# Attention scores from 64-row operands instead of zero-padded 128-row ones

**Trace summary.** The page is one execution under the profiler, slowest core; times in us unless marked ns, Lnnn a source line. Parts: engine busy times, 40 slices in busy tenths (PEclk is TensorE's granted clock), DMA queues, the critical chain, the costliest instruction groups (busy, mean ns, idle before and its releaser), DMA issues.

```text
span 1480.8 us, 19644 instructions
## 1 busy us (share of the span) xinstructions
PE 1328.3 (90%) x6536; PEld 1062.2 (72%) x6536; DVE 920.4 (62%) x1396; ACT 681.1 (46%) x1070; POOL 146.6 (10%) x215
## 2 busy tenths in 40 slices
PE   3699999999998999999989971999999999999962
PEld 0579888888885666888878861777777777777730
DVE  5411111111016776656668867899999999999948
ACT  0411111121126666861020111788888888888822
POOL 0000000000001111210000000111111111111055
PEclk9899999999999999999999985999999999999987
DMA  9401022133229541002453365969961656196163
GB/s 343 167 29 58 29 58 57 52 105 107 92 93 339 208 178 58 2 30 87 127 194 110 118 253 213 357 219 395 398 249 56 226 196 257 57 366 232 68 217 138
DMA packets 115057, 241.99 MB, mean 163 GB/s; under 512 B 15877, under 2 KB 45317, under 8 KB 112953
## 3 DMA queue, kind: packets, MB, share of 16 engines
q1 hardware_dynamic: 98408, 195.99, 37.3%
q0 software_dynamic: 6192, 22.55, 4.5%
q10 hardware_dynamic: 10400, 22.71, 4.0%
HBM read 198.16 MB, written 43.06 MB: 163 GB/s over the span
## 4 chain that ended last, share of the span: by engine, by line
PE 82%; DVE 10%; DMA 4%; ACT 2%; issue 2%; ACTq 0%; DVEq 0%; POOLq 0%; SPq 0%; POOL 0%
PE ps L1381 18%; PE ps L1383 18%; PE ps L1382 18%; PE ps L1449 4%; PE ps L1633 4%; PE ps L1637 3%; PE ps L1634 3%; PE ps L1512 2%; PE ps L1472 2%; PE ps L1434 2%; DMA A<-in_ada_w_dram 1%; DVE hh L1297 1%; PE ps L1623 1%; PE ps L1354 1%; PE ps L1558 1%
## 5 line engine op out<-in xcount | busy, mean ns | idle before, releaser
L1278 DVE TENSOR_TENSOR RL<-EXP,RH 128x1024 fp32r<-128x1024 f32 x312 | 367.5, 1218 | 9.3 <-ACT RH L839 7.1
L839 ACT CAST RH<-EXP 128x1024 fp32r x312 | 325.3, 1051 | 76.7 <-PE ps L1637 38.3
L949 DVE TENSOR_TENSOR WL<-WR,WH 128x2048 fp32r<-128x2048 f32 x21 | 48.1, 2290 | 241.0 <-ACT WH L713 241.0
L1381 PE MATMUL ps<-hTh,WH 128*128 128x512 f32 x480 | 187.9, 392 | 6.5 <-ACT hraw L721 6.5
L1382 PE MATMUL ps<-hTh,WL 128*128 128x512 f32 x480 | 187.6, 391 | 0.0
L1383 PE MATMUL ps<-hTl,WH 128*128 128x512 f32 x480 | 187.5, 391 | 0.0
L1381 PE MATMUL ps<-RH,xTh 128*128 128x512 f32 x416 | 162.7, 391 | 3.9 <-DVE RL L1278 3.9
L1383 PE MATMUL ps<-RL,xTh 128*128 128x512 f32 x416 | 162.5, 391 | 0.0
L1382 PE MATMUL ps<-RH,xTl 128*128 128x512 f32 x416 | 162.4, 390 | 0.0
L1381 PEld LDWEIGHTS ps<-hTh,WH 128*128 128x128 f32 x480 | 90.7, 189 | 25.6 <-ACT hraw L721 6.7
L1382 PEld LDWEIGHTS ps<-hTh,WL 128*128 128x128 f32 x480 | 90.7, 189 | 18.8
(11 more groups left out here) (296 smaller groups left out, 2266.3 us busy)
## 6 DMA issues: line engine op xcount, KB each, us to landing
EXP<-in_exp_w_dram SPq DMA_DIRECT2D x45, 2048.0 KB, 11.5
A<-in_ada_w_dram SPq DMA_DIRECT2D x8, 2048.0 KB, 10.0
WR<-in_w_in_dram SPq DMA_DIRECT2D x15, 1024.0 KB, 5.6
expert_rows<-ysb ACTq DMA_DIRECT2D x26, 512.0 KB, 4.6
gates<-gst ACTq DMA_DIRECT2D x32, 256.0 KB, 2.0
A<-in_ada_w_dram SPq DMA_DIRECT2D x8, 1024.0 KB, 10.6
expert_rows<-zero1k SPq DMA_DIRECT2D x4, 2048.0 KB, 18.0
gin<-gates SPq DMA_DIRECT2D x32, 256.0 KB, 2.9
```

The costliest lines, as they stand in the source:

```text
L839: nc.scalar.copy(RH[ch % 4][:, :], EXP[:, bass.ds(off + ch * 1024, 1024)]).then_inc(chunk_hi, 1)
L949: v.tensor_tensor(WL[ci % 2][:, :], WR[ci % 2][:, :], WH[ci % 2][:, :].bitcast(F32), ALU.subtract).then_inc(w_lo, 1)
L1278: v.tensor_tensor(RL[ch % 4][:, :], EXP[:, bass.ds(off + ch * 1024, 1024)], RH[ch % 4][:, :].bitcast(F32), ALU.subtract).then_inc(chunk_lo, 1)
L1381: mm(out_, lh, rh, start=first, stop=False)
```

**Timings so far.**

| what | value |
|---|---|
| time, median of 3 runs | 1485.4 us (1483.41 to 1487.79) |
| span of the profiled execution | 1480.8 us |
| busy, TensorE products (PE) | 1328.3 us, 90% |
| busy, weight loads (PEld) | 1062.2 us, 72% |
| busy, VectorE (DVE) | 920.4 us, 62% |
| busy, ScalarE (ACT) | 681.1 us, 46% |
| busy, GpSimd (POOL) | 146.6 us, 10% |
| chain of waits: score products of branch A (L1449) | 4% of the span |
| chain of waits: score products of branch B (L1434) | among the smaller rows |

**Reference program.**

```python
# branch A: 4 heads, 2 maps each, 64 channels a map, 1024 positions, blocks of 128 queries
for i in range(S // Q_BLOCK):
    q0 = i * Q_BLOCK
    kend = q0 + Q_BLOCK
    logits = jnp.einsum('bhmqd,bhmkd->bhmqk', q[:, :, :, q0:kend], k[:, :, :, :kend]) * scale
    logits = jnp.where(mask, logits + bias, -jnp.inf)
    p = jax.nn.softmax(logits, axis=-1)
    attn = p[:, :, 0] - lam_val * p[:, :, 1]
    outs.append(jnp.einsum('bhqk,bhkv->bhqv', attn, v[:, :, :kend]))
# branch B: 8 query heads over 2 key heads, 64 channels, a window of two chunks of 64
logits = jnp.einsum('bnqhgd,bnkhd->bnhgqk', qc, kband) * HD_B ** -0.5
p = jax.nn.softmax(jnp.concatenate([logits, sink], axis=-1), axis=-1)[..., :-1]
o = jnp.einsum('bnhgqk,bnkhd->bnqhgd', p, vband)
```

**Modification.** The padded query tile, its clearing and GpSimd's copies are removed. Each score product takes its 64 rows of the queries and the same 64 rows of the keys. In branch A the two maps' products are issued in turn for each stretch of 512 keys, after one wait for both logits of the unit ahead; in branch B one wait ahead of the unit takes the place of one ahead of each product.

```diff
-        qpad = at("qpad", 4, [P, 2, 2, P])
...
-            nc.gpsimd.memset(qpad[:, :, :, :], 0.0).then_inc(padz, 1)
-            pool.wait_ge(padz, 1)
...
-            for u in range(32):
-                h, i = u // NT, u % NT
-                if u >= 2:
-                    pool.wait_ge(scoreA, 2 * (u - 1))
-                for m in range(2):
-                    pool.wait_ge(*((padA, 2 * u + m) if u + m else (zero_set, 1)))
-                    nc.gpsimd.tensor_copy(qpad[64 * m:64 * m + 64, u % 2, m, :],
-                                          Qa[64 * m:64 * m + 64, h, i * P:(i + 1) * P]).then_inc(padA, 1)
...
             def scores_b(u):
-                i = u // 4
-                pe.wait_ge(padB, 2 * u + 2)
+                i, t = u // 4, u % 4
                 k0 = max(0, (i - 1) * P)
                 n = (i + 1) * P - k0
+                pe.wait_ge(*((logitB, 2 * (u - 2) + 2) if u >= 2 else (logitA, 64)))
                 for j in range(2):
-                    pe.wait_ge(*((logitB, 2 * (u - 2) + j + 1) if u >= 2 else (logitA, 64)))
                     b0 = (2 * (u % 2) + j) * BANK
-                    mm(ps[:, b0:b0 + n], qpad[:, u % 2, j, :], Kb[:, k0:k0 + n], start=True, stop=True).then_inc(scoreB, 1)
+                    rows = slice(64 * j, 64 * j + 64)
+                    mm(ps[:, b0:b0 + n], Qb[rows, t, i * P:(i + 1) * P], Kb[rows, k0:k0 + n], start=True, stop=True).then_inc(scoreB, 1)
...
-                    pe.wait_ge(padA, 2 * u + 2)
-                    for m in range(2):
-                        if u >= 1:
-                            pe.wait_ge(logitA, 2 * (u - 1) + m + 1)
-                        for c0 in range(0, n, 512):
-                            w = min(512, n - c0)
-                            last = mm(ps[:, 2 * m * BANK + c0:2 * m * BANK + c0 + w], qpad[:, u % 2, m, :], Ka[:, h, c0:c0 + w], start=True, stop=True)
-                        last.then_inc(scoreA, 1)
+                    if u >= 1:
+                        pe.wait_ge(logitA, 2 * u)
+                    for c0 in range(0, n, 512):
+                        w = min(512, n - c0)
+                        for m in range(2):
+                            rows = slice(64 * m, 64 * m + 64)
+                            last = mm(ps[:, 2 * m * BANK + c0:2 * m * BANK + c0 + w], Qa[rows, h, i * P:(i + 1) * P],
+                                      Ka[rows, h, c0:c0 + w], start=True, stop=True)
+                            if c0 + w == n:
+                                last.then_inc(scoreA, 1)
```

More of the change, by code:

```diff
@@ L252, in mixer_moe_kernel @@
         c_in, adab_in = sem("c_in"), sem("adab_in")
-        padz = sem("padz")
         silu_e, silu_v = sem("silu_e"), sem("silu_v")
@@ L264, in mixer_moe_kernel @@
         proj_mm, proj_v, proj_a = sem("proj_mm"), sem("proj_v"), sem("proj_a")
-        padA, scoreA, logitA, expA, attnA, trA, aT_ev, pvA, oA = (sem("padA"), sem("scoreA"), sem("logitA"), sem("expA"), sem("attnA"),
+        scoreA, logitA, expA, attnA, trA, aT_ev, pvA, oA = (sem("scoreA"), sem("logitA"), sem("expA"), sem("attnA"),
                                                     sem("trA"), sem("aT_ev"), sem("pvA"), sem("oA"))
-        padB, scoreB, logitB, expB, trB, bT_ev, pvB, oB = (sem("padB"), sem("scoreB"), sem("logitB"), sem("expB"), sem("trB"),
+        scoreB, logitB, expB, trB, bT_ev, pvB, oB = (sem("scoreB"), sem("logitB"), sem("expB"), sem("trB"),
                                              sem("bT_ev"), sem("pvB"), sem("oB"))
@@ L626, in _ @@
             nc.gpsimd.memset(zero1k[:, :], 0.0).then_inc(zero_set, 1)
-            for g in [x for x in range(NGRP) if groups[x][1] == "qa"][-2:]:
-                pool.wait_ge(proj_a if groups[g][3] == "a" else proj_v, taken(g))
-            for u in range(32):
-                h, i = u // NT, u % NT
-                if u >= 2:
-                    pool.wait_ge(scoreA, 2 * (u - 1))
-                for m in range(2):
-                    pool.wait_ge(*((padA, 2 * u + m) if u + m else (zero_set, 1)))
-                    nc.gpsimd.tensor_copy(qpad[64 * m:64 * m + 64, u % 2, m, :],
-                                          Qa[64 * m:64 * m + 64, h, i * P:(i + 1) * P]).then_inc(padA, 1)
[L637 to L641, removed]
-                for m in range(2):
-                    pool.wait_ge(*((padB, 2 * u + m) if u + m else (padA, 64)))
-                    nc.gpsimd.tensor_copy(qpad[64 * m:64 * m + 64, u % 2, m, :],
-                                          Qb[64 * m:64 * m + 64, t, i * P:(i + 1) * P]).then_inc(padB, 1)
             pool.wait_ge(tabs, 1)
```

**Forecast.** TensorE was taken to set the pace in both attention stages, with VectorE becoming branch A's limit at about 120 us. The sum was 1485.4 - 20 - 12 - 1 = 1452 us, range 1438 to 1473.

**Outcome.** Run time went down by 0.59%.

The changed kernel takes 1476.99 us (median of 6 runs, 1475.58 to 1479.75) beside 1485.17 us for the kernel before in the same comparison: ratio 0.9941, 95% interval 0.9924 to 0.9958. It is faster by about 8 us, not by 33. The profiled execution has a span of 1474.6 us beside 1480.8.

What follows compares the result with a forecast made beforehand.

Steps and rivals of the forecast that it cites:

- Half of the score time goes from TensorE: Both attention stages: the two maps' products overlap on upper and lower 64 rows; some 32 of about 65 us go in branch A.
- Branch A gives 20 us, down to a limit of about 120 set by VectorE: Branch A: VectorE's 102.6 us of work plus starting stalls and handoffs becomes the limit, so about 20 us rather than 32.
- Branch B gives 12 us, 14 less 2 for weight loads: Branch B: halving 32 scores of 0.87 us gives 14 us, less some 2 for weight loads showing at 256 columns.
- GpSimd's copies give 1 us: Attention stages: GpSimd's copies and the waits for them go too, worth perhaps 1 us.
- The way to the other side: Attention: no f32 row-group overlap, or shape changes stop TensorE; map 0's score starts later; near 1497 us; slower 0.07.
- What follows attention carries the saving through: Behind attention: the later stages wait for attention's end, so the saving should carry through to the total.

**Why the prediction was wrong.**

The direction was right; the size was not. Forecast were 33 us, 20 in branch A, 12 in branch B and 1 from GpSimd's copies; the measured gain is 8 us (1485.17 to 1476.99, ratio 0.9941).

- **Half of the score time goes from TensorE: right.** With both products of a pair put on the same 64 rows, a pair of 256 keys took 1.13 us; on the upper and lower 64 rows it took 0.70: the overlap is complete. In branch A the score products were busy for 43.5 us instead of 70.8, so 27 us went of the 32 counted on. The Trainium skill, TensorEngine Tiling (Array Packing), section Key Properties, says that different tiles can load weights and multiply in parallel; the trace agrees with those numbers.
- **Branch A gives 20 us, down to a limit of about 120 set by VectorE: wrong, and the largest miss.** It gave 5.6 us (141.7 to 136.1). VectorE never became the limit: it has the same 102.8 us of work and still waits 35.5 us for scores, where it waited 37.1. To overlap, the two maps' products are issued in turn, behind one wait for both logits of the unit ahead, so the first map lost its earlier start and VectorE and TensorE work more nearly one after the other: TensorE waited 11.8 us for logits ahead of the scores, where it had waited 0.8. With the padded operands kept and only this order and wait taken over, branch A grew from 141.7 to 150.7 us and the kernel from 1485.9 to 1497.08. With one 128-row product a unit, so without a change of shape, letting the scores start after the first map's logits took branch A from 137.9 to 129.1 us, but the granted clock rose in it too. In the changed kernel with a wait for each map the products started earlier and overlapped less, and the kernel took 1476.51 us, the same. So the order with its wait is a shown cause, at 9 us with padded operands; what it costs in the changed kernel was not measured by itself. Even at 129.1 us branch A stood about 7 us above the forecast, with VectorE waiting 29.2 us for scores and TensorE's transposes waiting 22.3 us for the maps that VectorE combines; that the order of TensorE's work is behind this is argued and was not tried. The shape changes cost nothing that shows in branch A: 137.9 us without them, 136.1 and 138.4 with them.
- **Branch B gives 12 us, 14 less 2 for weight loads: the term taken off was mis-sized.** Branch B gave 2.2 us (71.2 to 69.0). No row or run shows the 2 us. Each unit enters the 64-row shape for its scores and leaves it for transposes and value products, and in the regular stretch that costs TensorE 0.35 us of the 0.43 saved: a unit went from 2.19 to 2.11 us only. Three runs show it: with the product time of before but in the 64-row shape a unit took 2.54 us; with the short product time and no change of shape 1.76 us, just 0.43 under 2.19; with half as many changes 1.94 us. Over the whole of branch B the changes of shape cost 6.7 us (69.0 against 62.3 without them). The other 5 us of the 14 are not there to be had even without them (71.2 to 62.3 is 8.9), as the first four units have only 128 keys and others are held up by VectorE and ScalarE, to 2.14 us a unit in one stretch. The same section of the Trainium skill says "Changing tiling mode (not just tile) drains the TensorE"; the trace agrees, at 0.35 us for the way in and out.
- **GpSimd's copies give 1 us: not tested alone.** In the profile before, TensorE's weight loads for the scores had waited 1.2 us for them in branch A and its products 0.4; both waits are gone.
- **The way to the other side held the right mechanisms and tied them to the wrong outcome.** It named the shape change, at 0.15 us a unit where the regular stretch of branch B shows 0.35, and the late start of the first map, but with the score time staying as it was. They came together with full overlap, and ate most of it.
- **What follows attention carries the saving through: right.** The stages behind branch B took 821.3 us after and 820.7 before in the two profiles.

The main cause of the small gain is therefore twofold. In branch A the overlapping products are issued in turn behind a merged wait, which cost 9 us where the operands were left as they were. In branch B entering and leaving the 64-row shape takes back 0.35 of 0.43 us a unit, 6.7 us over the branch. Both are shown by runs that isolate them; how the loss in branch A splits between this wait, the lower clock in its first head and the order of TensorE's work stays open.

**What to carry to other kernels.**

Array packing pays by the stretch, not by the product: put the price of one entry and one exit, measured, against the time saved between them, and batch the small-shape products (half as many changes gave back half of the price). Products that are to overlap must be issued side by side, so look at what each waited for before: if one used to start on an earlier signal, the overlap is bought with that head start. And the busy time of the next engine is a floor only where nothing makes it wait in turn.

**What the runs showed of the hardware.**

A change between 128-row and 64-row operands cost about 0.10 us on the way in (value products to scores, 0.99 against 0.89 to 0.90 us) and 0.25 us on the way out (scores 0.20 longer than their passes, transposes 0.05 longer), at full clock, and the weights of the next shape were not loaded ahead.

A lower clock followed the lighter work on TensorE. At the start of branch A it waits for VectorE to combine the first unit's maps, and VectorE for the first exponentials; from 452 to 457 us TensorE was busy 0.51 us of 5 in the changed kernel, and 2.05 before. The granted clock (the number behind POOL's count) then stayed at 0.50, the 1.2 GHz level, up to 462 us and came back late:

```profile
452.00:457.00 5.00, 0.51 (x3) 0.18 (x1) 2.02 (x9) 3.58 (x11) 0.00 (x0) 0.50 1.06 337
457.00:462.00 5.00, 4.65 (x12) 2.17 (x14) 3.72 (x12) 3.21 (x11) 0.00 (x0) 0.50 1.03 411
462.00:467.00 5.00, 5.00 (x26) 3.24 (x23) 3.56 (x9) 3.02 (x11) 0.00 (x0) 0.67 1.05 391
467.00:472.00 5.00, 4.21 (x28) 2.74 (x27) 4.89 (x9) 4.97 (x11) 0.00 (x0) 1.00 1.09 386
```

Before, these four stretches had 0.71, 0.61, 1.00 and 1.00. The first head of branch A was 1.3 us longer than before (33.6 against 32.3 us), while the other three were 6.9 us shorter together; how much of that head is the clock and how much the merged wait was not separated.
